# GLA products of values, scores and token keys in three rounded passes instead of one fp32 product

### What is the reference?

```python
D_MODEL = 2048; SEQ = 256; DEC_BATCH = 8; DEC_SEQ = 16
C_HEADS = 8; C_DK = 256; C_DV = 512

def gla_block(S, inputs):
    q, k, v, gk = inputs
    L = q.shape[2]
    b = jnp.cumsum(gk, axis=2)
    b_end = b[:, :, -1:, :]
    qf = q.astype(jnp.float32) * jnp.exp(b)
    kf = k.astype(jnp.float32) * jnp.exp(-b)
    causal = jnp.tril(jnp.ones((L, L), dtype=bool))
    scores = jnp.where(causal, jnp.einsum('bhtd,bhsd->bhts', qf, kf), 0.0).astype(v.dtype)
    o = (jnp.einsum('bhts,bhsv->bhtv', scores, v)
         + jnp.einsum('bhtd,bhdv->bhtv', qf.astype(v.dtype), S.astype(v.dtype)))
    k_tail = (k.astype(jnp.float32) * jnp.exp(b_end - b)).astype(v.dtype)
    S_new = (jnp.exp(b_end[:, :, 0, :, None]).astype(S.dtype) * S
             + jnp.einsum('bhsd,bhsv->bhdv', k_tail, v).astype(S.dtype))
    return S_new.astype(S.dtype), o

def odd_mixer(h, S0, block, w_in, w_gk2, b_gk, gla_g, w_out):
    ...
    q, k, v, z, lr = jnp.split(proj, np.cumsum(O_SPLITS)[:-1].tolist(), axis=-1)
    ...
    o, S = run_blocks(gla_block, S0, (q, tr(k, C_DK), tr(v, C_DV), tr(gk, C_DK)), block)
    y = rms_norm(o.transpose(0, 2, 1, 3), gla_g).reshape(B, L, C_WIDTH) * jax.nn.silu(z)
    return y @ w_out, S
```

### What was edited?

The values, the masked scores and the token keys are each kept in two fp32r parts, a rounded one and the rest, and each of their fp32 products becomes three fp32r products. ScalarE writes the high parts, with a new copy for the scores; VectorE writes the low parts. VectorE's subtraction, not ScalarE's copy, now frees an accumulator. The order on both engines changes: ScalarE copies the first value tile ahead of one weight split, VectorE masks the scores (in all heads but the first) ahead of the key and value work and of a split. The low parts of scores and keys lie in the half of `yT_lo` that is free then, the rest in a second, fp32r name for the same `work` buffer. In `to_states` the twelve products of a group go part by part, four banks at a time.

```diff
+        with nc.sbuf_tensor("work", [P, 10262], F32) as work:
+            pass
+        work_r = sb("work_r", [P, 10262], F32R)
...
+        v_part = [rounded(5908, NT, W), rounded(2580, NT, W)]
+        sT_part = [rounded(5140, W), yT_low(1024, W)]
+        kt_part = [rounded(1812, NT, DK), yT_low(0, NT * DK).rearrange("p (t d) -> p t d", t=NT)]
+        ko_part = [rounded(C0 + 1026, DK), yT_low(NT * DK, DK)]
...
-                act.activation(ktok[:, 0:2, :], T[0][:, :].rearrange("p (t d) -> p t d", t=2), ACT.Copy)\
+                act.activation(kt_part[0][:, 0:2, :], T[0][:, :].rearrange("p (t d) -> p t d", t=2), ACT.Copy)\
                    .then_inc(s["kt_done"], 1)
                 act.wait_ge(s["kt_full"], h * 2 + 2)
-                act.activation(ktok[:, 2, :], T[1][:, 0:DK], ACT.Copy, scale=parity[:, 0:1])
-                act.activation(koc, T[1][:, 0:DK], ACT.Copy, scale=parity[:, 1:2]).then_inc(s["kt_done"], 1)
+                act.activation(kt_part[0][:, 2, :], T[1][:, 0:DK], ACT.Copy, scale=parity[:, 0:1])
+                act.activation(ko_part[0], T[1][:, 0:DK], ACT.Copy, scale=parity[:, 1:2]).then_inc(s["kt_done"], 1)
                 split(r + 3, 2)
-                split(r + 3, 3)
                 act.wait_ge(s["x_added"], oi * NT + LEAD)
                 for t in range(NT):
                     acc_ready(act, t, ai + 1, r + 3)
-                    act.activation(vc[:, t, :], acc[:, t, :], ACT.Copy).then_inc(acc_out[t], 1)
+                    act.activation(v_part[0][:, t, :], acc[:, t, :], ACT.Copy).then_inc(s["v_high"], 1)
+                    if t == 0:
+                        split(r + 3, 3)
+                act.wait_ge(s["sT_done"], h + (B_HEADS + 1) + LEAD)
+                act.activation(sT_part[0], sTc, ACT.Copy).then_inc(s["sT_high"], 1)
                 split(r + 4, 0)
...
                 split(r + 3, 1)
+
+                def scores_masked():
+                    dve.wait_ge(s["sc_full"], h + (B_HEADS + 1))
+                    apart(dve)
+                    dve.copy_predicated(sTc, mask_u, SC[:, :]).then_inc(s["sT_done"], 1)
+
+                def keys_low():
+                    dve.wait_ge(s["kt_done"], h * 2 + 2)
+                    dve.tensor_tensor(kt_part[1][:, 0:2, :], T[0][:, :].rearrange("p (t d) -> p t d", t=2),
+                                      kt_part[0][:, 0:2, :].bitcast(F32), ALU.subtract)
+                    for low, high, c in ((kt_part[1][:, 2, :], kt_part[0][:, 2, :], 0), (ko_part[1], ko_part[0], 1)):
+                        last = dve.scalar_tensor_tensor(out=low, in0=T[1][:, 0:DK], scalar=parity[:, c:c + 1],
+                                                        in1=high.bitcast(F32), op0=ALU.mult, op1=ALU.subtract)
+                    last.then_inc(s["kt_low"], 1)
+
+                def v_low(t):
+                    dve.wait_ge(s["v_high"], h * NT + (t + 1))
+                    dve.tensor_tensor(v_part[1][:, t, :], acc[:, t, :], v_part[0][:, t, :].bitcast(F32), ALU.subtract)\
+                       .then_inc(acc_out[t], 1)
+
+                if not first:
+                    scores_masked()
+                keys_low()
+                dve.wait_ge(s["qm_done"], h + (B_HEADS + 1))
+                v_low(0)
                 split(r + 3, 2)
-
-                dve.wait_ge(s["sc_full"], h + (B_HEADS + 1))
-                apart(dve)
-                dve.copy_predicated(sTc, mask_u, SC[:, :]).then_inc(s["sT_done"], 1)
+                v_low(1)
+                v_low(2)
+                if first:
+                    scores_masked()
+                dve.wait_ge(s["sT_high"], h + 1)
+                dve.tensor_tensor(sT_part[1], sTc, sT_part[0].bitcast(F32), ALU.subtract).then_inc(s["sT_low"], 1)
                 split(r + 3, 3)
...
+            def mm3(out, a, b, start=True, stop=True):
+                mm(out, a[0], b[0], start, False)
+                mm(out, a[0], b[1], False, False)
+                return mm(out, a[1], b[0], False, stop)
...
                     for t in range(NT):
                         pe.wait_ge(acc_out[t], ai + 2 + LEAD)
-                    pe.wait_ge(s["sT_done"], h + (B_HEADS + 1) + LEAD)
+                    pe.wait_ge(s["sT_low"], h + 1)
                     pe.wait_ge(s["gk_done"], h * KH + KH)
-                    mm(OB[0][:, :], sTc[:, 0:P], vc[:, 0, :])
-                    mm(OB[1][:, :], sTc[:, P:2 * P], vc[:, 0, :], True, False)
-                    mm(OB[1][:, :], sTc[:, 2 * P:3 * P], vc[:, 1, :], False, True).then_inc(s["o_full"], 1)
-                    pe.wait_ge(s["kt_done"], h * 2 + 2)
+                    v = [[part[:, t, :] for part in v_part] for t in range(NT)]
+                    sT = [[part[:, P * i:P * i + P] for part in sT_part] for i in range(4)]
+                    mm3(OB[0][:, :], sT[0], v[0])
+                    mm3(OB[1][:, :], sT[1], v[0], True, False)
+                    mm3(OB[1][:, :], sT[2], v[1], False, True).then_inc(s["o_full"], 1)
+                    pe.wait_ge(s["kt_low"], h + 1)
                     for kt in range(KH):
                         for t in range(2):
-                            ins = mm(T[kt][:, :], ktok[:, t, P * kt:P * kt + P], vc[:, t, :], t == 0, t == 1)
+                            ins = mm3(T[kt][:, :], [part[:, t, P * kt:P * kt + P] for part in kt_part], v[t], t == 0, t == 1)
                         ins.then_inc(s["pst_full"], 1)
-                    mm(SC[:, :], sTc[:, 3 * P:4 * P], vc[:, 2, :], True, False)
+                    mm3(SC[:, :], sT[3], v[2], True, False)
                     pe.wait_ge(s["qm_done"], h + (B_HEADS + 1))
...
-                    for cc in (c, c + 1):
-                        for i in range(2):
-                            b = gla_sample(cc, i)
-                            g0, k_tok = 32 * (b // 2), (ktok[:, 2, :], koc)[b % 2]
-                            mm(up_bank(cc, i)[:, :], k_tok[g0:g0 + 32, P * kt:P * kt + P], vc[g0:g0 + 32, 2, :])\
-                                .then_inc(s["up_full"], 1)
+                    for kp, vp in ((0, 0), (0, 1), (1, 0)):
+                        for cc in (c, c + 1):
+                            for i in range(2):
+                                b = gla_sample(cc, i)
+                                g0, k_tok = 32 * (b // 2), (kt_part[kp][:, 2, :], ko_part[kp])[b % 2]
+                                ins = mm(up_bank(cc, i)[:, :], k_tok[g0:g0 + 32, P * kt:P * kt + P],
+                                         v_part[vp][g0:g0 + 32, 2, :], kp + vp == 0, kp == 1)
+                                if kp:
+                                    ins.then_inc(s["up_full"], 1)
```

More of the change, by code:

```diff
@@ L134, in build @@
         qmask = sb("qmask", [P, KH, NB, 32])
-        work = sb("work", [P, 10262])
         lr3 = sb("lr3", [P, NTOK], F32R)
+        with nc.sbuf_tensor("work", [P, 10262], F32) as work:
+            pass
+        work_r = sb("work_r", [P, 10262], F32R)
         neg_half, zero = cst[:, 0:3], cst[:, 3:4]
@@ L139, in build, with carve @@
         sq, ms, rstd, fac = small[:, 8:11], small[:, 12:15], small[:, 16:19], small[:, 20:23]
-        def carve(at, *shape):
-            v = work[:, at:at + int(np.prod(shape))]
+        def carve(at, *shape, of=work):
+            v = of[:, at:at + int(np.prod(shape))]
             if len(shape) == 2:
@@ L191, in build @@
         gk3 = yT[0][:, 4, 0:DK]
-        wlr_raw, koc = carve(C0 + 1026, KT, RANK), carve(C0 + 1026, DK)
+        wlr_raw = carve(C0 + 1026, KT, RANK)
         gkw = carve(0, DK)
@@ L197, in build @@
         bb = carve(1812, KH, NTOK)
-        ktok = carve(1812, NT, DK)
         qd, kd = carve(2580, KH, NTOK), carve(3348, KH, NTOK)
@@ L205, in build, with rounded, yT_low @@
         sTc = carve(8468, W)
+        def rounded(at, *shape):
+            return carve(at, *shape, of=work_r)
+        def yT_low(at, n):
+            return yT[1][:, 4:8, :].rearrange("p a b -> p (a b)")[:, at:at + n]
+        v_part = [rounded(5908, NT, W), rounded(2580, NT, W)]
+        sT_part = [rounded(5140, W), yT_low(1024, W)]
+        kt_part = [rounded(1812, NT, DK), yT_low(0, NT * DK).rearrange("p (t d) -> p t d", t=NT)]
+        ko_part = [rounded(C0 + 1026, DK), yT_low(NT * DK, DK)]
         wlr = yT[0][:, :, :].rearrange("p a b -> p (a b)")[:, 0:KT * 3 * RANK].rearrange("p (k c r) -> p k c r", k=KT, c=3)
@@ L222, in build @@
             gl_const lrw_in lrw_hi lrw_done lrT_low lrT_sum lrT_full ones_done lrT_hi lrT_done gkw_in gkw_hi gkw_done gk_full gk_ln
-            gk_done rp_done op_done dif_done exp_done dec_done lev_used kt_full kt_done edge_in fg_in x_stated xg_done
+            gk_done rp_done op_done dif_done exp_done dec_done lev_used kt_full kt_done kt_low sT_high sT_low v_high edge_in fg_in x_stated xg_done
             final_low final_done y_out""".split()
```

### What did one profiled run look like?

One profiled execution on the slowest core, in us unless ns is written; L12 is line 12 of the kernel. 1 busy time (PEld: TensorE's weight loads), 2 busy tenths in 40 slices (PEclk: granted clock), 3 DMA queues, 4 the chain that ended last, 5 costly groups with the idle time before them and its releaser, 6 DMA issues.

```text
span 2694.2 us, 35532 instructions
## 1 busy us (share of the span) xinstructions
PE 2652.6 (98%) x13493; PEld 2092.8 (78%) x13493; DVE 1269.1 (47%) x1848; ACT 869.5 (32%) x1202; POOL 533.3 (20%) x628
## 2 busy tenths in 40 slices
PE   6999999999999999999999999999999999999997
PEld 4667777777888888888878787886978787887976
DVE  2243333334444545355556454544554364554555
ACT  2332222222222332323324533422433333422431
POOL 3110120002311103111123121231122121231114
PEclk9999999999999999999999999999999999999999
DMA  9978686658654456455554364655455464655554
GB/s 346 342 249 305 210 269 229 217 206 275 196 175 144 159 161 209 127 176 176 175 164 137 106 232 160 202 153 184 153 198 186 125 219 154 210 160 179 165 198 145
DMA packets 298107, 523.73 MB, mean 194 GB/s; under 512 B 27617, under 2 KB 158833, under 8 KB 297449
## 3 DMA queue, kind: packets, MB, share of 16 engines
q1 hardware_dynamic: 257618, 388.12, 43.9%
q0 software_dynamic: 40064, 132.69, 14.6%
q10 hardware_dynamic: 288, 1.05, 0.1%
HBM read 460.78 MB, written 60.96 MB: 194 GB/s over the span
## 4 chain that ended last, share of the span: by engine, by line
PE 95%; SPq 1%; DMA 1%; DVE 1%; issue 1%; POOL 0%; DVEq 0%; ACT 0%; POOLq 0%; ACTq 0%
PE acc L1809 78%; PE turn L1809 9%; PE scores L1809 3%; PE mixed L1809 3%; SPq L428 1%; PE mixed L2001 0%; DMA state<-in_w_mod 0%; DMA state<-in_state_gla 0%; PE turn L2160 0%; DMA work<-gate_rows 0%; PE turn L2013 0%; DMA out<-state 0%; PE turn L2310 0%; DVEq L1442 0%; POOL hT_lo L559 0%
## 5 line engine op out<-in xcount | busy, mean ns | idle before, releaser
L1809 PE MATMUL acc<-whi,hT_hi 128*128 128x512 f32 x2112 | 835.6, 396 | 3.0 <-POOL hT_lo L559 2.6
L1809 PE MATMUL acc<-wlo,hT_hi 128*128 128x512 f32 x2112 | 823.3, 390 | 0.0
L1809 PE MATMUL acc<-whi,hT_lo 128*128 128x512 f32 x2112 | 821.7, 390 | 0.1
L1181 DVE TENSOR_TENSOR wlo<-raw,whi 128x1024 fp32r<-128x1024 f32 x413 | 516.5, 1262 | 611.1 <-ACT whi L805 611.1
L805 ACT ACTIVATE whi<-raw 128x1024 fp32r<-128x1024 f32 x413 | 433.7, 1058 | 904.5 <-PE acc L1809 846.5
L1809 PEld LDWEIGHTS acc<-whi,hT_hi 128*128 128x128 f32 x2112 | 396.4, 188 | 138.9 <-issue 55.0
L1809 PEld LDWEIGHTS acc<-whi,hT_lo 128*128 128x128 f32 x2112 | 396.3, 188 | 85.4 <-POOL hT_lo L745 0.5
L1809 PEld LDWEIGHTS acc<-wlo,hT_hi 128*128 128x128 f32 x2112 | 396.7, 188 | 78.3
L1192 DVE TENSOR_TENSOR wlo<-raw,whi 128x1024 fp32r<-128x1024 f32 x131 | 166.1, 1272 | 307.9 <-ACT whi L819 307.4
L1809 PE MATMUL acc<-whi,yT_hi 128*128 128x512 f32 x768 | 301.2, 392 | 0.4 <-DVE work L1454 0.4
L1809 PE MATMUL acc<-wlo,yT_hi 128*128 128x512 f32 x768 | 299.2, 390 | 0.0
(11 more groups left out here) (283 smaller groups left out, 2514.5 us busy)
## 6 DMA issues: line engine op xcount, KB each, us to landing
raw<-in_w_in_o SPq DMA_DIRECT2D x384, 256.0 KB, 3.3
state<-in_w_mod SPq DMA_DIRECT2D x128, 512.0 KB, 5.6
raw<-in_w_in_e SPq DMA_DIRECT2D x256, 256.0 KB, 3.0
raw<-in_w_in_e SPq DMA_DIRECT2D x96, 512.0 KB, 7.3
out<-state POOLq DMA_DIRECT2D x96, 512.0 KB, 3.8
state<-in_state_gla POOLq DMA_DIRECT2D x64, 512.0 KB, 7.6
raw<-in_w_out_o SPq DMA_DIRECT2D x128, 256.0 KB, 3.6
raw<-in_w_out_e SPq DMA_DIRECT2D x32, 512.0 KB, 8.3
```

The costliest lines, as they stand in the source:

```text
L1181: dve.tensor_tensor(wlo[jj][:, :, :], raw[jj][:, :, :], whi[jj][:, :, :].bitcast(F32), ALU.subtract).then_inc(s["lo_ready"], 1)
L1809: return pe.matmul(out, lhsT, rhs, start=start, stop=stop, skip_group_check=True)
```

### How fast was the old version?

| | us |
|---|---|
| median of 3 runs | 2697.25 (2697.2 to 2697.91) |
| profiled execution | 2695.79 |
| its span | 2694.2 |
| TensorE busy | 2652.6 (98%) |
| VectorE busy | 1269.1 (47%) |
| ScalarE busy | 869.5 (32%) |
| granted TensorE clock, mean | 0.998 |

### What was predicted before the run?

The prediction took TensorE, busy 98% of the span, to bound the kernel. Savings of 12 us (128-row products) and 11 us (32-row groups) less 1 us of stalls gave 22 us off 2697, so 2675 us, range 2669 to 2688.

### Did it help?

The edit saved 0.5% of the run time.

The kernel takes 2684.32 us (median of 5 runs, 2681.2 to 2687.23) against 2697.25 us, a ratio of 0.995 with a 95% interval of 0.9939 to 0.9961. It is 12.9 us or 0.5% faster. The forecast was 2675 us, with a range of 2669 to 2688 us.

What follows compares the result with a forecast made beforehand.

Steps and rivals of the forecast that it cites:

- TensorE bounds the place: Prompt part of a GLA head: TensorE, busy 98% of the span, waits for nothing where the change acts.
- The 128-row products save about 12 us: Eight 128x512 products a head: 6.96 us to 5.5 us in three passes, 1.4 to 1.5 us a head saved.
- A group of 32-row products falls to between 0.7 and 0.85 us: Key products, four abreast: from 1.07 us a group, saving 0.25 to 0.4 us each, 8 to 13 us over 32.
- The added VectorE and ScalarE work stays hidden: Low parts, about 3.7 us of VectorE a head, ready in time; stalls up to 0.3 us a head, 0 to 2 us.
- The strongest other side: 32-row groups: twelve passes not abreast take 2.8 us, 54 us more in all, about 2739 us; given little, slower 0.08.

### Why was the prediction right about the direction and gave too much to the small products?

The main cause of the gain is that three rounded passes take less TensorE time than one fp32 product, in a kernel whose TensorE is busy 98% of the span. The eight 128-row products of a head went from 6.96 to 5.64 us and each of its four groups of 32-row products from 1.07 to 0.90 us, 16.0 us over eight heads. With the groups alone put back to fp32 the kernel took 2688.0 us and a group 1.07 us; with the 128-row products alone put back it took 2691.7 us and the stretch 6.96 us; the kernel after took 2684.3 us, and the one before 2697.25 us.

- *TensorE bounds the place, so what it saves there shortens the kernel.* Right. The shorter products save 16.0 us. Between the first head's products and the last matmul 15.8 us show, 0.7 us of them shorter waits, so 15.1 us are left of the 16.0, and 0.9 us are what the added work could have cost.
- *The 128-row products save about 12 us, from passes of 0.23 us.* Right in mechanism and slightly too high: they saved 8 x 1.32 = 10.6 us. The passes were as forecast: seven of a head's eight products took 0.69 us each, 0.231 a pass. But the last one took 0.10 us longer until the state reads started, and an fp32 product does the same: with these products in fp32, seven took 0.86 us each and the last 0.95. The forecast set the old 6.96 us, with that step in it, against 5.5 us without it. The Trainium skill, "FP8 and Floating Point Precision", section "TensorE Precision Notes", states that a true fp32 product is four passes through the array. The trace fits that, with 0.858 / 4 = 0.2145 us each; it has two records for such a product, not one a pass. A rounded pass took 8% more than that, so going from four passes to three saved 19%, not 25%.
- *A group of 32-row products falls to between 0.7 and 0.85 us and 32 of them save 8 to 13 us, 11 in the middle.* This is the step that failed. A group took 0.90 us and they saved 5.4 us. I multiplied a pass by three and left out what a group costs besides its passes. With one pass a group took 0.43 us and with three 0.90 us: 0.23 us for each wave (four matmuls abreast, one on each row group) and 0.20 us fixed. The old 1.07 us fits the same fixed part: (1.07 - 0.20) / 4 = 0.22 us a pass, close to the 0.2145 us of the 128-row products. So 0.87 us of passes became 0.70 us, and 0.17 us was all there was to win. The subtraction was off as well: from 1.07 us to between 0.7 and 0.85 is 0.22 to 0.37 us, 7 to 12 us over 32 groups and not 8 to 13. The difference of 5.6 us between 11 and 5.4 is the larger part of the 9 us by which the forecast time was too low; the 128-row products add 1.4 us. Both errors go the same way, and the measured time lies in the stated range only because it reached 13 us above 2675.
- *The added VectorE and ScalarE work stays hidden, 0 to 2 us in all.* Right: TensorE never waited for a low part. In seven heads the chain of low parts was done 2.0 us before TensorE needed it, in the first 0.75 us before. What the work costs otherwise is at most about 1 us, and no run separates it. With all low parts left out the step from head to head was 0.14 us shorter (117.56 against 117.70 us), but the weight products sped up about as much, by 0.9 us in all against 1.1, in a kernel that kept the low parts and took the 32-row groups in fp32. The median of 2681.7 us is too close to 2684.3 us to show it.
- *The strongest other side, 2739 us: rounded 32-row products don't run abreast.* It did not occur. Four banks start within 0.01 us of each other, and within 0.03 us even with the twelve matmuls issued bank by bank (0.92 us a group, 2683.1 us). The Trainium skill, "TensorE: Matmul & The Clock Gate", section "Why this matters for your kernels", gives 3.07 times for four 32-row tiles of 512 columns. The trace agrees that they run abreast, but the factor here hangs on the length of the burst: twelve passes of 0.23 us in 0.90 us are 3.1 times, and four in 0.43 us, in the kernel with one pass, are 2.1 times.

What is left is small and only in part assigned. The span of the profiled executions fell by 14.6 us, the medians by 12.9 us. In the profiled pair 0.8 us went to a longer wait for modulation weights at the start and 0.4 us to what follows the last matmul, which is the way from 15.8 to 14.6 us. From the first head's products on the granted clock was 1.00 in both. The five timed runs of the kernel after lie between 2681.2 us at a mean granted clock of 0.998 and 2687.2 us at 0.996, and 0.001 of 2680 us is 2.7 us. So the slower of these runs are those with the lower clock; that the change itself lowers it isn't shown, as 22 later runs of the kernel before lie between 0.996 and 0.999 too.

### What carries over to other kernels?

Price a short burst of small matmuls as a fixed part plus a rate, and get both from two burst lengths: here 0.20 us plus 0.23 us for each wave of four matmuls, so a quarter fewer passes gave 16%. A stretch that is read from a trace has its last step in it; a price made of passes alone must not be set against it. When the work that feeds a saturated TensorE is moved to VectorE, look for the moment at which TensorE asks for it, not at the amount: 4 us more a head was hidden behind weight products, with 2.0 us to spare in seven heads and 0.75 us in the first. When a change is 0.5% of the time, read it from steps between equal marks in two traces, since the start of the kernel alone moves by 3 us, and take out the waits that have nothing to do with it: one wait for a DMA was 0.2 us in one trace and 1.6 in another.

### What did the runs show of the hardware that was not expected?

- The order of issue of 32-row matmuls on different rows hardly matters: with the three passes of a bank one behind the other, a group took 0.92 us, against 0.90 us in waves. The Trainium skill, "TensorE: Matmul & The Clock Gate", section "The mechanism", says that matmuls start and end strictly in program order. The trace of the kernel with the passes bank by bank differs: the third matmul of the program's order, a low-key product into the first bank, starts at 1964.67 with its like, after products of the three other banks, which all stand behind it in the program, have started by 1964.13 and 1964.47. The measurement decides here.
- A rounded pass of 512 columns took 0.231 us in these products where a quarter of an fp32 product is 0.2145 us. The cause is open.
- Three passes with the same weights each time took 5.69 us for the 24 matmuls of a head, not less than the 5.64 us with other weights for the third pass.
